# Input stage of a two-layer encoder: the gating half first, tile by tile, and the mixing beside the recurrent columns

## The edit

The columns of v are now projected first, token tile by token tile. Each tile of 128 tokens is scaled by its norm factor and by the gain row (`GROW`, a broadcast load) before it is turned, half the features at a time, and the loads of x and of the first weight slab are interleaved. `zf` follows, with its group of 384 columns first; the token mixing, the first pair's lora products and the preparation of kk are done at fixed places inside it. `zu` comes last, with the turn of the values inside; the product with u and its split into hi and lo go to its evacuation and into the first pair. The barrier is replaced by waits on single semaphores.

```diff
-    gemm("zf", a["ab_w_in"][0], [[(512 * g, 512)] for g in range(3)] + [[(1536, 384)]], 0, DC, [4, 4, 4, 3])
+    gemm("zv", a["ab_w_in"][0], [[(2432, 512)]], 0, DC, 4)
+    gemm("zf", a["ab_w_in"][0], [[(1536, 384)]] + [[(512 * g, 512)] for g in range(3)], 0, DC, [3, 4, 4, 4])
     gemm("zu", a["ab_w_in"][0], [[(1920, 512)]], 0, DC, 4)
-    gemm("zv", a["ab_w_in"][0], [[(2432, 512)]], 0, DC, 4)
...
+    def zf_beside_act(A):
...
+            elif s == 5:
+                prep_tanh_act(e, 0, 0, 6)
+                prep_tanh_act(e, 0, 1, 4)
+            elif s == 6:
+                prep_exp_act(e, 0)
+            elif s == 7:
+                for j in range(NJ):
+                    e.wait_ge(S("rw0_ss"), j + 1)
+                    e.activation(SQN[j][:, :], PS[:, 4 + j, :], ACT.Sqrt, bias=SM[:, 24:25]).then_inc(S("rw0_norm"), 1)
+        return beside
...
+    def zf_beside_dve(V):
...
+            elif s == 4:
+                e.wait_ge(S("c_in"), C_IN)
+                for g in range(SGU_G):
+                    e.wait_ge(S("sgu_mm"), g + 1)
+                    e.scalar_tensor_tensor(SGS[g][:, :].rearrange("p (n q) -> p n q", n=NT),
...
+            elif s == 5:
+                unit_dve(V)
+            elif s == 6:
+                prep_scan_dve(V, 0)
+                e.wait_ge(*at("zf", "ev", 11))
                 for j in range(NJ):
                     V.mine(e.tensor_scalar(KK[:, j, :], ZS[ZK + j][:, :], col("rwkv_k_k", j), None, ALU.mult))
                 V.wait_mine()
                 for j in range(NJ):
                     e.tensor_tensor(SQN[j][:, :], KK[:, j, :], KK[:, j, :], ALU.mult).then_inc(S("rw0_sq"), 1)
...
+            elif s == 7:
                 for j in range(NJ):
                     e.wait_ge(S("rw0_norm"), j + 1)
                     V.mine(e.reciprocal(SQN[j][:, :], SQN[j][:, :]))
...
                     e.tensor_tensor(KK[:, j, :], KK[:, j, :], SQN[j][:, :], ALU.mult).then_inc(S("kk"), 1)
...
+    def zf_amid_pe(T):
...
+            elif (gi, si, b) == (1, 1, 1):
+                e.wait_ge(S("wst"), 1)
+                e.wait_ge(S("sgu_vg"), NT)
+                for g in range(SGU_G):
+                    for n in range(NT):
+                        mm = e.matmul(PS[:, 4 + g, n * P:n * P + P], VG[:, n, g * P:g * P + P], WST[:, g, :],
+                                      start=True, stop=True)
+                    mm.then_inc(S("sgu_mm"), 1)
+            elif (gi, si, b) == (2, 1, 1):
+                e.wait_ge(S("rw0_tanh"), 1)
+                e.wait_ge(S("sgu_s"), SGU_G)
+                lora_pe(e, 0, 0, 6)
+                lora_pe(e, 0, 1, 4)
+            elif (gi, si, b) == (3, 1, 1):
+                e.wait_ge(S("p_lorafree"), 2)
                 for j in range(NJ):
...
+                    e.matmul(PS[:, 4 + j, :], rk("bones"), SQN[j][:, :], start=True, stop=True).then_inc(S("rw0_ss"), 1)
...
     def rw0_dve(V):
-        e = V.e
-        e.wait_ge(S("w_lo"), fence)
-        prep_scan_dve(V, 0)
-
-        e.wait_ge(*at("zu", "done", 4))
+        V.e.wait_ge(S("w_lo"), fence)
         prep_key_dve(V, 0)
         prep_scale_dve(V, 0)
...
+    def zu_amid_pe(T):
...
+            if (si, b) == (1, 2):
+                e.wait_ge(S("rw0_norm"), NJ)
+                e.wait_ge(*at("zf", "ev", ZN))
+                for t in range(NT):
+                    for j in range(NJ):
+                        mm = e.transpose(PS[:, 4 + t, j * P:j * P + P], ZS[ZV + j][:, t * P:t * P + P], ident)
+                    mm.then_inc(S("rw0_vtp"), 1)
...
+        def evac(gi, b, n):
+            if b == 0:
+                e.wait_ge(S("kk"), NJ)
+            if b == NT - 1:
+                values(0)
+                values(1)
+            e.activation(UG[:, b, :], PS[:, b, :], ACT.Gelu_apprx_tanh).then_inc(sem("zu", "ev"), 1)
...
+    def sgu_low_dve(V):
...
+    def first_pe(T):
...
+        first_turn_pe(e, 0)
+        first_turn_pe(e, 1)
+        for b in range(NT):
+            e.wait_ge(*at("n0", "lo", FIRST.index((0, b)) + 1))
+            if b == 0:
+                e.wait_ge(S("w_first_lo"), 1)
+                bank_pe(e, "zv", 0, 0, 0, [0, 1], hhi, hlo)
+                e.wait_ge(S("w_lo"), 1)
+                mm = bank_pe(e, "zv", 0, 0, 0, [2, 3], hhi, hlo)
+            else:
+                mm = bank_pe(e, "zv", 0, 0, b, range(4), hhi, hlo)
+            for n in ((2, 3), (4, 5), (6,), (7,))[b]:
+                first_turn_pe(e, n)
...
+        V.e.scalar_tensor_tensor(XN[:, t, :], X[:, t, :], SM[:, 8 + t:9 + t], GROW[:, :], ALU.mult, ALU.mult)\
+            .then_inc(sem("n0", "xn"), 1)
...
+    def first_act(A):
+        first_square_act(A, 0)
+        A.e.wait_ge(S("raw_first"), 16)
+        first_hi_act(A, 0)
+        first_square_act(A, 1)
+        A.e.wait_ge(S("raw_in0"), raw_level[0])
+        first_hi_act(A, 1)
+        first_hi_tile_act(A, 0)
+        first_square_act(A, 2)
...
-        setup_pe(T)
-
-        first_slab_pe(T)
...
-        gemm_pe(T, "zu", hhi, hlo, tokens_out=False, beside=zu_beside_pe(T))
-        rw0_pe(T)
-        gemm_pe(T, "zv", hhi, hlo)
-        mix0_pe(T)
-        T.meet()
+        first_pe(T)
+        gemm_pe(T, "zv", hhi, hlo, amid=first_amid_pe(T), only=[(0, 1)])
+        gemm_pe(T, "zf", hhi, hlo, tokens_out=False, amid=zf_amid_pe(T))
+        gemm_pe(T, "zu", hhi, hlo, tokens_out=False, amid=zu_amid_pe(T))
...
+            load_x(e, 0, 1)
+            load_first(e, 0)
+            load_x(e, 1, 2)
+            load_first(e, 1)
+            load_x(e, 2, NT)
+            load_slab(e, 1)
```

More of the change, by code:

```diff
@@ L159, in build @@
     WST = sb("WST", [P, 4, P], r3 + 16384)
-    SQN = [sb(f"SQN{j}", [P, SEQ], r3 + 18432 + 2048 * j) for j in range(NJ)]
+    SQN = [sb(f"SQN{j}", [P, SEQ], r3 + 2048 * j) for j in range(NJ)]
     SQ1 = sb("SQ1", [P, 512], r3 + 26624)
-    BT = [sb(f"BT{i}", [P, SEQ], r3 + 22528 + 2048 * i) for i in range(2)]
+    SGS = [sb(f"SGS{g}", [P, SEQ], r3 + 18432 + 2048 * g) for g in range(SGU_G)]
     w0 = 16384
@@ L169, in build @@
     KPD = sb("KPD", [P, 2, NT, P], w0 + 28672)
+    BT = [sb(f"BT{g}", [P, SEQ], w0 + 16384 + 2048 * g) for g in range(SGU_G)]
     AXT = sb("AXT", [P, 2, 8, P], w0 + 32768)
@@ L180, in build @@
     SQ = sb("SQ", [P, D], R0 + 49152 + 8192 + 16384)
+    GROW = sb("GROW", [P, D], R0 + 49152 + 8192 + 16384 + 4096)
     MNT = [sb(f"MHI{k}", [P, MEM], R0 + 1024 * k, F32R) for k in range(DC)]
@@ L336, in __init__ @@
             self.own = Tally(S(f"{name}_own"))
-            self.met = 0
             self.split = 0
@@ L344, in wait_mine @@
             self.e.wait_ge(self.own.sem, self.own.n)
[L346 to L352, removed]
     def place(i):
@@ L960, in build, with zf_chunk @@
     ZN = 15
+    def zf_chunk(gi, b):
+        return ZW + b if gi == 0 else 4 * (gi - 1) + b
     def zf_act(A):
         def evac(gi, b, n):
-            c = gi * 4 + b
+            c = zf_chunk(gi, b)
             A.e.activation(ZS[c][:, :], PS[:, b, :], ACT.Copy, scale=SM[:, 200 + c:201 + c]).then_inc(S("zf_main"), 1)
@@ L977, in zf_dve @@
         return evac
[L979 to L985, removed]
-        def beside(s):
[L988 to L994, removed]
+    def zf_beside_act(A):
+        e = A.e
+        def beside(s):
+            if s == 1:
+                e.wait_ge(S("factors"), 1)
+            elif s == 2:
+                e.wait_ge(*at("zf", "ev", 3))
+                e.activation(ZS[ZW][:, :], ZS[ZW][:, :], ACT.Tanh).then_inc(S("rw0_tanh"), 1)
+                e.activation(ZS[ZG][:, :], ZS[ZG][:, :], ACT.Tanh, scale=0.5).then_inc(S("rw0_tanh"), 1)
+                e.wait_ge(S("wst_tp"), 1)
+                e.activation(WST[:, :, :], PS[:, 4, :].rearrange("p (g q) -> p g q", g=4), ACT.Copy).then_inc(S("wst"), 1)
+            elif s == 5:
[4 more added lines that the diff above has]
+            elif s == 7:
                 for j in range(NJ):
-                    A.e.wait_ge(S("rw0_ss"), j + 1)
-                    A.e.activation(SQN[j][:, :], PS[:, 4 + j, :], ACT.Sqrt, bias=SM[:, 24:25]).then_inc(S("rw0_norm"), 1)
+                    e.wait_ge(S("rw0_ss"), j + 1)
+                    e.activation(SQN[j][:, :], PS[:, 4 + j, :], ACT.Sqrt, bias=SM[:, 24:25]).then_inc(S("rw0_norm"), 1)
         return beside
-    def zu_beside_dve(V):
+    def zf_beside_dve(V):
         e = V.e
@@ L1005, in beside @@
             if s == 0:
-                e.wait_ge(*at("zf", "ev", ZN))
+                factors_dve(V)
+            elif s == 2:
+                e.wait_ge(S("rw0_tanh"), 2)
+                e.tensor_scalar(ZS[ZG][:, :], ZS[ZG][:, :], 0.5, 0.5, ALU.mult, ALU.add)
+            elif s == 4:
[3 more added lines that the diff above has]
+                    e.scalar_tensor_tensor(SGS[g][:, :].rearrange("p (n q) -> p n q", n=NT),
+                                           PS[:, 4 + g, :].rearrange("p (n q) -> p n q", n=NT), col("sgu_v_gain", g),
```

(237 more changed lines are left out.)

16 lines of the change are left out of this document (1 added, 15 removed).

## The program it belongs to

```
h = rms_norm(x, mix_norm[0])               # 512 tokens x 1024
z = h @ ab_w_in[0]                         # 1024 x 2944: 1920 recurrent columns, then u (512), v (512)
a_out = rwkv7_bidirectional(z[..., :1920], ...)
#   token shift; r, k, v, wl, al, gl; kk = k*k_k / sqrt(sum(k*k_k squared per head) + 1e-12)
#   decay from tanh(wl) @ w2, rate from al @ a2, then the recurrence over 8 heads in both directions
u, v = split(gelu(z[..., 1920:]))
vg = rms_norm(v, v_gain)                   # per token
s  = einsum('gpq,bnqgc->bnpgc', w_s, vg) + b     # mixes 128 tokens, 4 groups of 128 columns
b_out = u * s
x = x + concat([a_out, b_out]) @ ab_w_out[0]
# then cross-attention, a gated MLP, and a second layer; the change leaves them alone
```

## Where the time went without the edit

| what | value |
| --- | --- |
| median of the timed executions | 1769.87 us |
| profiled execution (span) | 1768.3 us |
| TensorE (PE) busy | 1700.9 us, 96% |
| VectorE (DVE) busy | 1045.2 us, 59% |
| ScalarE (ACT) busy | 814.6 us, 46% |
| GpSimd (POOL) busy | 448.2 us, 25% |
| chain that ended last | PE 71%, DVE 11%, ACT 7%, POOL 5% |

### Profiler output for the unedited kernel

One profiled execution on the slowest core, in us unless ns is written; L12 is line 12 of the kernel. 1 busy time (PEld: TensorE's weight loads), 2 busy tenths in 40 slices (PEclk: granted clock), 3 DMA queues, 4 the chain that ended last, 5 costly groups with the idle time before them and its releaser, 6 DMA issues.

```text
span 1768.3 us, 29693 instructions
## 1 busy us (share of the span) xinstructions
PE 1700.9 (96%) x12781; PEld 1393.5 (79%) x12781; DVE 1045.2 (59%) x1312; ACT 814.6 (46%) x1233; POOL 448.2 (25%) x403
## 2 busy tenths in 40 slices
PE   7998899999999999999999999999999999999999
PEld 6877787778887787888877887668888888788877
DVE  5477666545343565675677445874534356675667
ACT  5243555535553334443445235874554243453343
POOL 2001222120010373225410211450010066114620
PEclk9999999989999999999999999999999999999999
DMA  7210000133331475356533222003421375356623
GB/s 251 84 48 1 4 4 28 51 132 131 103 112 48 163 242 198 134 200 217 185 133 115 95 96 72 1 1 119 143 80 63 96 250 198 135 192 237 207 98 141
DMA packets 116925, 212.70 MB, mean 120 GB/s; under 512 B 4247, under 2 KB 50938, under 8 KB 116794
## 3 DMA queue, kind: packets, MB, share of 16 engines
q1 hardware_dynamic: 103239, 159.59, 26.8%
q0 software_dynamic: 13264, 51.09, 8.0%
q10 hardware_dynamic: 291, 0.12, 0.0%
HBM read 185.62 MB, written 25.17 MB: 119 GB/s over the span
## 4 chain that ended last, share of the span: by engine, by line
PE 71%; DVE 11%; ACT 7%; POOL 5%; issue 3%; DMA 3%; DVEq 0%; POOLq 0%; ACTq 0%
PE PS L440 46%; PE PS L547 10%; POOL DW L680 3%; DMA diff_dn<-DW 2%; DVE WLO L406 1%; ACT WHI L395 1%; PE PS L1908 1%; DVE SS L2211 1%; PE PS L1877 1%; PE PS L1220 1%; PE PS L946 1%; PE PS L1371 1%; PE PS L1333 1%; DVE AT L2223 1%; PE PS L2042 1%
## 5 line engine op out<-in xcount | busy, mean ns | idle before, releaser
L406 DVE TENSOR_TENSOR WLO<-WRAW,WHI 128x2048 fp32r<-128x2048 f32 (+1 forms) x106 | 248.7, 2357 | 296.5 <-ACT WHI L395 296.5
L440 PE MATMUL PS<-HIS,WHI 128*128 128x512 f32 x856 | 335.0, 391 | 4.2 <-DVE LOS L2386 1.5
L440 PE MATMUL PS<-HIS,WLO 128*128 128x512 f32 x856 | 333.2, 389 | 0.0
L440 PE MATMUL PS<-LOS,WHI 128*128 128x512 f32 x856 | 333.1, 389 | 0.0
L395 ACT ACTIVATE WHI<-WRAW 128x2048 fp32r<-128x2048 f32 (+1 forms) x107 | 203.1, 1907 | 230.5 <-PE PS L440 182.8
L440 PE MATMUL PS<-WHI,HIS 128*128 128x512 f32 x608 | 241.3, 397 | 1.1 <-DVE LOS L737 1.1
L440 PE MATMUL PS<-WLO,HIS 128*128 128x512 f32 x608 | 238.4, 392 | 0.0
L440 PE MATMUL PS<-WHI,LOS 128*128 128x512 f32 x608 | 238.0, 391 | 0.0
L440 PEld LDWEIGHTS PS<-HIS,WHI 128*128 128x128 f32 x856 | 160.7, 188 | 41.6 <-issue 3.2
L440 PEld LDWEIGHTS PS<-HIS,WLO 128*128 128x128 f32 x856 | 160.7, 188 | 33.6
L440 PEld LDWEIGHTS PS<-LOS,WHI 128*128 128x128 f32 x856 | 160.7, 188 | 33.1 <-issue 0.2
(11 more groups left out here) (326 smaller groups left out, 2845.5 us busy)
## 6 DMA issues: line engine op xcount, KB each, us to landing
WRAW<-ffn_w_up SPq DMA_DIRECT2D x88, 512.0 KB, 5.0
RW<-ffn_w_down POOLq DMA_DIRECT2D x22, 1024.0 KB, 7.3
diff_dn<-DW POOLq DMA_DIRECT2D x22, 1024.0 KB, 5.3
WRAW<-cross_wkv SPq DMA_DIRECT2D x16, 1024.0 KB, 5.0
PW<-diff_dn SPq DMA_DIRECT2D x8, 1536.0 KB, 8.9
WRAW<-diff_w_in SPq DMA_DIRECT2D x12, 1024.0 KB, 5.2
WRAW<-ab_w_in SPq DMA_DIRECT2D x10, 1024.0 KB, 5.6
PW<-diff_dn SPq DMA_DIRECT2D x8, 1280.0 KB, 7.6
```

The costliest lines, as they stand in the source:

```text
L406: V.e.tensor_tensor(part(WLO[place(i)], i), part(WRAW[raw_slot[i]], i), part(WHI[place(i)], i).bitcast(F32), ALU.subtract).then_inc(S("w_l ...
L440: mm = e.matmul(o, l, r, start=(si == 0 and kk == 0 and q == 0), stop=(si == len(steps) - 1 and kk == nk - 1 and q == 2))
```

## A guess before measuring

TensorE was taken to bound the stage; -6 -2 +1 +9.5 and up to +2 gave +2.5 to +4.5, less about 1 for small waits: about +2 us, so 1772 us, range 1763 to 1777 us.

## Measured

Change in run time: +1.0%.

The changed kernel took 1790.48 us (median of 4, 1785.45 to 1796.49) against 1770.47 us of the kernel before beside it: ratio 1.0104, 95% interval 1.0079 to 1.0130. By the medians it is 20 us slower, well outside the predicted range of 1763 to 1777 us. (The ratio is an estimate of its own and not the quotient of the two medians, which is 1.0113.)

What follows compares the result with a forecast made beforehand.

Steps and rivals of the forecast that it cites:

- TensorE bounds this stage, and the tail of 13 us shrinks to 1 us, less 5.8 us of turn and mixing: Between TensorE's last projection products and the first pair: turn and mixing move into the stream, 6 us gained.
- TensorE idles 9 to 10 us at the first bank of the u half behind the reciprocals, and 2 us more go in a slower restart: Last recurrent group: VectorE's reciprocals and products delay the first evacuation; +9.5 us, and up to +2 for the restart.
- The start gives nothing: the first product comes 3.3 us earlier and 24 turns cost 3.1 us: Kernel start: first product near 12 us instead of 15.27, but 24 turns move behind it; no net gain.
- The small waits that were to give 1 us: Small waits at the start were to go, taking about 1 us off the sum.
- About 2 us back at the first pair, about 1 us lost to the split of the gated product: First pair: products slow after 6.13 us of idling speed up, -2 us; splitting pair 0's gated product on VectorE, +1 us.
- The strongest slow case is idling in full length, a low clock behind it and a start that waits for loads: 1777 us: Clearly slower end: full idling, low clock at restart, interleaved start waiting for loads; 1777 us, 0.36 for slower by over 0.2%.

## Afterwards

### Why the prediction was wrong

The forecast was 1772 us, unchanged or slightly slower; the changed kernel took 1790.48 us against 1770.47 (ratio 1.0104, 1.0079 to 1.0130). The main cause is two losses on TensorE's path, each larger than 10 us: the new start, which the forecast put at nothing, and four reciprocals of VectorE, which it had priced. With the start of before put back alone the kernel took 1774.19 us, 16.3 us less. Of this, 10.9 us are the order of work in the start (ScalarE rounds the second weight slab behind the last token tiles, and GpSimd takes its half of the first slab behind four tiny powers): with only those orders changed the kernel took 1779.54 us. The four reciprocals, which VectorE does ahead of copying the last recurrent group out of PSUM, cost 12.6 us: with them spread between the copies it took 1777.85 us. With the orders and the reciprocals mended it took 1767.27 us, so the two account for all of the slowdown.

In the profiles the first pair of heads starts 18.8 us later than before (180.93 against 162.13 us), and this can be added up: 12.1 us by which the second slab starts later and 3.0 us for its slow first products, 11.1 us at the reciprocals, less 6.6 us for the tail and less 1.3 us for a wait for an evacuation that ended at 39.44 us in the kernel before and is gone. That makes 18.3; the 0.5 us left are not assigned.

- **"TensorE bounds this stage, and the tail of 13 us shrinks to 1 us, less 5.8 us of turn and mixing": right.** From the last projection product to the first pair 13.2 us passed before and 1.3 us after; the mixing took 3.57 us and the turn 1.75 us inside the stream, so 6.6 us are gained. With the start of before and the reciprocals spread, the first pair started 8.4 us earlier than in the kernel before and the kernel took 1763.64 us.
- **"TensorE idles 9 to 10 us at the first bank of the u half behind the reciprocals, and 2 us more go in a slower restart": right.** It waited 9.2 us, from 144.9 to 154.16 us, and the next 72 products took 18.27 us, where 96 take 21.77 us at full speed (72 would take 16.3): 1.9 us.
- **"The start gives nothing: the first product comes 3.3 us earlier and 24 turns cost 3.1 us": this step failed, and it is nearly the whole miss.** The first product came 1.8 us earlier, at 13.51 us. But the second slab began at 39.17 us, where it began at 27.1 before, 12.1 us later, and its first 36 products took 11.20 us instead of 8.2. So the start cost 15.1 us in the profile, where the forecast had 0. (The small waits that were to give 1 us gave 1.3.) The step counted the turns and the loads, and did not follow the queues of ScalarE and GpSimd. Of the first slab's longer time (20.8 us from the first product to the last turn, before 11.8), 2.9 us are the wait for GpSimd, 3.5 the turns (1.71 + 0.87 + 0.44 + 0.45 in the chain), and most of the rest the 12 products at 0.43 us. Then comes the wait of 4.9 us: ScalarE rounds the second slab only after the last turned tile, at 34.9 us. Moving that one split ahead of the last two tiles gave 8.6 us (1781.91 us). Even with the orders mended, the second slab starts 2.0 us later than with the start of before (28.51 against 26.56 us).
- **"About 2 us back at the first pair, about 1 us lost to the split of the gated product": the first of the right kind but too large, the second not seen.** The pair's first 64 products took 1.20 us instead of 1.99. A little later the same 32 products start at 195.25 us, before at 177.53: the lag has shrunk from 18.8 to 17.7 us, so 1.1 us came back in all, and no loss of 1 us shows up to there.
- **"The strongest slow case is idling in full length, a low clock behind it and a start that waits for loads: 1777 us": two of three came, the third was another thing.** The idling (9.2 us) and the low clock (granted 0.54 behind it) came. Loads were waited for only ahead of the first product (2.00 us by ScalarE for the first half slab, 1.96 us by VectorE for the gain row), which still came earlier than before. What cost time was the program order of other engines: the second slab's rounding, when it was reached at 34.9 us, waited for no transfer.

Of TensorE's clock: after its idle time of 4.9 us the clock was granted at 0.50 (the level of 1.2 GHz) from 39 to 43 us, and after the 9.2 us at 0.54 from 154 to 158 us:

```profile
39.00:43.00 4.00, 3.83 (x9) 3.06 (x10) 1.78 (x2) 0.00 (x0) 0.00 (x0) 0.50 0.68 198
...
154.00:158.00 4.00, 3.84 (x10) 3.09 (x11) 3.90 (x7) 0.00 (x0) 0.00 (x0) 0.54 0.00 0
```

Each row gives the window, its length, the busy time and count of TensorE, its weight loads, VectorE, ScalarE and GpSimd, then the granted clock. The waits of 4.9 and 9.2 us thus cost 7.9 and 11.1 us. The slow restart is not a fixed price: in the four kernels that have the wait of 9.2 us, the 72 products behind it took 17.97 to 19.38 us, 1.6 to 3.1 us more than at full speed. The Trainium skill, page "TensorE: Matmul & The Clock Gate", section "Part 1: The HAM clock gate", calls the low rate the default and says that activity releases it; by that rule a stall costs more than its length, and the trace agrees, with 3.0 and 1.9 us.

### What to carry to other kernels

Each engine takes its work in the order of its program: here GpSimd's half slab could have been taken at 12 us and began at 16.91, behind four tiny powers. So when a start is interleaved, write down for each engine what stands ahead of the next slab's split: a tile that waits for TensorE, or a tiny operation that waits for the last load, holds back work whose data has long arrived. Long VectorE work that nobody needs at once belongs behind, or between, the evacuations that free the next group's PSUM banks (here 12.6 us). Price a wait of TensorE with its slow restart (here 3.0 us behind 4.9 and 1.9 behind 9.2), and sum an overlap's gain only after both ends of the stage have been followed queue by queue.

### What was not expected of the hardware

- The first 12 products of the changed kernel stood 0.43 us apart, after turns of 1.09 and 1.12 us with 2.06 us of idling between; in the kernel before, 33 turns run almost without a break from 7.74 us come first, and the products stand 0.23 us apart from the first on. Here the early first product was worth less because the products behind it ran slowly.
- The scaling of a tile on VectorE took 1.28 us alone and 3.35 us when it began at 16.98 us beside GpSimd's subtraction (16.91 to 19.25 us). A product of 0.69 us took 2.27 us when it began at 142.32 us beside GpSimd (141.65 to 144.05 us). The Trainium skill, page "SBUF — State Buffer", section "SBUF: two separate sides", describes a port pair shared by the two engines that one operation holds to its end while the other is blocked. The trace agrees: 19.25 - 16.98 = 2.27 us of blocking and about 1.1 us of work.
- Executions of one kernel spread by up to 11 us (1785.45 to 1796.49 for the changed one). With TensorE's products of the two profiles matched one by one, its lag behind the kernel before is 18 to 19 us through the pairs, 21.7 us after 400 us, 24.7 us after 1270 us and 26 at the end, with no new wait there; so single profiles cannot be compared by their spans to better than that.
